# A hybrid decoder step on one Trainium2 core: work on TensorE from the first microsecond, and one gather product for two pairs of experts

## What was changed

Three things. At the start VectorE zeroes a tile `warm`, and TensorE multiplies it by itself twenty times before it waits for anything else; eight more such products stand behind the token transposes. The identity is loaded alone and first, then tokens and the first 256 columns of weight tile 0, then its other 512 columns, and only then the rest of the tables; each gets a semaphore of its own, and the first transposes wait for identity and block 0 alone.

In the experts, one gather serves two pairs: the products read both selections, 256 columns, in four parts (k = 0 to 3) of two channel chunks, alternating between TOK_A and TOK_B. `xg` doubles and moves to the end of the arena. The odd step has no gather and its turn uses TOK_B. The transposes of an even pair move into the scatter of the same step, between its two token blocks.

```diff
-        def keep_busy(pe, bank, n):
+        warm = mixT[:, 0, 0:P]
+
+        def keep_busy(pe, bank, n, tile=ident):
...
-                    pe.wait_ge(s_x, 16 * 3)
+                    pe.wait_ge(*((s_x_rest, 32) if t else (s_x, 16)))
...
-            w = wait_slot(pe, 0, m)
+            if k < 2:
+                pe.wait_ge(s_w_first, 16)
+                w = ring[:, slot_of(m), :]
+            else:
+                w = wait_slot(pe, 0, m)
...
         def moe_pos_pe(pe, L):
 
             pe.wait_ge(s_sel, L + 1)
+            pe.wait_ge(s_const, 36)
...
-                        pool.wait_ge(s_ga[L], 2 * n - 2)
+                        pool.wait_ge(s_ga[L], 4 * i)
...
+        def gather_pe(pe, L, n, k):
+
+            pe.wait_ge(s_pm[L], 6 * n + 12)
+            for c in range(2 * k, 2 * k + 2):
+                for tile in range(7):
+                    m = 3 * NSA if tile == 6 else P
+                    ins = pe.matmul(ps[:, TOK_A + k % 2, (c % 2) * 2 * P:(c % 2 + 1) * 2 * P],
+                                    xb[0:m, tile, c * P:(c + 1) * P], pm[0:m, :, tile // 3, :],
+                                    start=tile == 0, stop=tile == 6)
             ins.then_inc(s_ga[L], 1)
+
+        def turn_bank(q):
+            return TOK_B if q else WORK
...
+                if not last and q:
+                    pe.wait_ge(s_xg[L], 2 * (n + 1) + hf + 3)
+                if not last and q == 0 and hf:
+                    pe.wait_ge(s_pgtc[L], 2 * (n + 1) + 2)
...
             def first(n, q, it):
+                for k in range(4):
+                    if k == 2:
+                        turn_pe(pe, L, n, q)
+                    if k >= 2:
+                        pe.wait_ge(s_xg[L], 2 * n + k - 1)
+                    gather_pe(pe, L, n, k)
                 up_pe(pe, L, n, q, it)
+                hidden_pe(pe, L, n)
...
-            sp.dma_start(square[:, :], a["c_square"]).then_inc(s_const, 16)
-            sp.dma_start(misc[:, :], a["c_misc"]).then_inc(s_const, 16)
+            sp.dma_start(ident, a["c_square"][:, 0:P]).then_inc(s_ident, 16)
...
+            sp.dma_start(dst[:, :, 0:256], src[:, :, 0:256]).then_inc(s_w_first, 16)
+            sp.dma_start(dst[:, :, 256:768], src[:, :, 256:768]).then_inc(s_ring[0][0], 16)
+            sp.dma_start(square[:, P:3 * P], a["c_square"][:, P:3 * P]).then_inc(s_const, 16)
+            sp.dma_start(misc[:, :], a["c_misc"]).then_inc(s_const, 16)
...
         def _(pe):
-            pe.wait_ge(s_const, 36)
+            pe.wait_ge(s_pad, 1)
+            keep_busy(pe, 7, 20, warm)
+            pe.wait_ge(s_ident, 16)
             xt_pe(pe, 0)
+            keep_busy(pe, 7, 8, warm)
             ev_state_pe(pe)
```

More of the change, by code:

```diff
@@ L273, in norm_order @@
             return LN_ORDER[turn - 1] if turn else (0, 1, 2)
-        def keep_busy(pe, bank, n):
+        warm = mixT[:, 0, 0:P]
+        def keep_busy(pe, bank, n, tile=ident):
             for _ in range(n):
-                pe.matmul(ps[:, bank, 0:P], ident, ident, start=True, stop=True)
+                pe.matmul(ps[:, bank, 0:P], tile, tile, start=True, stop=True)
         def turned_block(turn, t, hf):
@@ L1422, in down_pe @@
             for hf in range(2):
-                if not last:
-                    pe.wait_ge(s_xg[L], 2 * (n + 1) + hf + 1)
+                if not last and q:
+                    pe.wait_ge(s_xg[L], 2 * (n + 1) + hf + 3)
+                if not last and q == 0 and hf:
+                    pe.wait_ge(s_pgtc[L], 2 * (n + 1) + 2)
                 for j in range(2):
@@ L1430, in down_pe, with scatter_pe @@
                 ins.then_inc(s_dn[L], 1)
-        def scatter_pe(pe, L, n, q):
-            def samples():
-                for part in range(3):
-                    for d in range(4):
-                        pe.matmul(ps[32 * d:32 * d + 32, ACC_SAMPLES, 0:256], pgt[:, q, 2 * P:NT],
-                                        yb[:, part, 256 * d:256 * d + 256], start=False, stop=False)
+        def scatter_pe(pe, L, n, q, between=None):
             pe.wait_ge(s_yc[L], 4 * n + 4)
-            samples()
+            for part in range(3):
+                for d in range(4):
+                    pe.matmul(ps[32 * d:32 * d + 32, ACC_SAMPLES, 0:256], pgt[:, q, 2 * P:NT],
+                              yb[:, part, 256 * d:256 * d + 256], start=False, stop=False)
             for t in range(2):
+                if t and between:
+                    between()
                 for part in range(3):
@@ L1444, in scatter_pe @@
                         pe.matmul(ps[:, 2 * t + hf, :], pgt[:, q, t * P:(t + 1) * P],
-                                        yb[:, part, hf * BANK:(hf + 1) * BANK], start=False,
-                                        stop=False)
+                                  yb[:, part, hf * BANK:(hf + 1) * BANK], start=False, stop=False)
         def scatter_last_pe(pe, L, n, q):
@@ L1503, in moe_pairs_act, with tokens @@
             act.wait_ge(s_disp, L + 1)
-            def tokens(n, hf):
-                act.wait_ge(s_ga[L], 2 * n + hf + 1)
-                act.activation(MO["xg"][:, 4 * hf:4 * hf + 4, :], ps[:, TOK_A + hf, :].rearrange("p (c s) -> p c s", c=4),
+            def tokens(n, k):
+                act.wait_ge(s_ga[L], 2 * n + k + 1)
+                act.activation(MO["xg"][:, :, 2 * k:2 * k + 2, :].rearrange("p q c s -> p c q s"),
+                               ps[:, TOK_A + k % 2, :].rearrange("p (c q s) -> p c q s", c=2, q=2),
                                ACT.Copy).then_inc(s_xg[L], 1)
@@ L1530, in first @@
             def first(n, q, it):
-                tokens(n, 0)
-                tokens(n, 1)
+                for k in range(4):
+                    tokens(n, k)
                 silu(n)
+                hidden(n)
             def step(n, q, it):
-                tokens(n, 0)
-                hidden(n - 1)
-                tokens(n, 1)
+                if q == 0:
+                    tokens(n, 0)
+                    tokens(n, 1)
+                    hidden(n - 1)
+                    tokens(n, 2)
+                    tokens(n, 3)
                 parts(n - 1)
                 silu(n)
+                if q == 0:
+                    hidden(n)
             def last(n, q, it):
```

77 lines of the change are left out of this document (39 added, 38 removed).

## The computation

```
proj = jnp.einsum('btd,de->bte', x, w_in)                    # layer 0, 1024 -> 1792
...
scores = jax.nn.sigmoid(jnp.einsum('nd,de->ne', xf, w_router))
gate = gate / jnp.sum(gate, -1, keepdims=True) * ROUTED_SCALE  # of the top 8
hb = jax.nn.silu(xb @ w_gate[e]) * (xb @ w_up[e])              # 1024 -> 256, per expert
y = hb @ w_down[e]                                             # 256 -> 1024
routed = jax.ops.segment_sum(y_sorted * gate_sorted[:, None], tok_sorted, num_segments=N)
shared = (jax.nn.silu(xf @ ws_gate) * (xf @ ws_up)) @ ws_down
```

## Baseline

| | us |
|---|---|
| median of three runs | 1656.67 (1651.53 to 1657.88) |
| the profiled execution, time | 1658.13 |
| its span, first to last instruction | 1656.0 |
| TensorE busy in it | 1599.0 |
| VectorE, ScalarE, GpSimd busy | 489.0, 438.2, 230.2 |

### Profiler output for the unedited kernel

One profiled execution on the slowest core, in us unless ns is written; L12 is line 12 of the kernel. 1 busy time (PEld: TensorE's weight loads), 2 busy tenths in 40 slices (PEclk: granted clock), 3 DMA queues, 4 the chain that ended last, 5 costly groups with the idle time before them and its releaser, 6 DMA issues. The chain is left out here.

```text
span 1656.0 us, 29299 instructions
## 1 busy us (share of the span) xinstructions
PE 1599.0 (97%) x11420; PEld 880.3 (53%) x11420; DVE 489.0 (30%) x1302; ACT 438.2 (26%) x848; POOL 230.2 (14%) x645
## 2 busy tenths in 40 slices
PE   7899999999999999999999989999999999999996
PEld 5664645454454544546667776645454454544542
DVE  2535722222222222223022333732222222222224
ACT  1244422222222222223012332522222222222223
POOL 0000221112111121200010300031112121121200
PEclk9889999999999999999999999999999999999998
DMA  9977999999999999957268676999999999999990
GB/s 309 313 249 262 378 392 393 367 359 370 357 375 368 358 370 356 377 222 303 93 253 289 233 262 238 397 365 397 370 361 370 356 375 369 359 369 358 375 366 30
DMA packets 105859, 540.81 MB, mean 327 GB/s; under 512 B 10773, under 2 KB 13589, under 8 KB 71636
## 3 DMA queue, kind: packets, MB, share of 16 engines
q1 hardware_dynamic: 104080, 536.82, 84.4%
q0 software_dynamic: 1664, 3.26, 0.6%
q10 hardware_dynamic: 68, 0.08, 0.0%
HBM read 535.69 MB, written 59.58 MB: 359 GB/s over the span
## 5 line engine op out<-in xcount | busy, mean ns | idle before, releaser
L1408 PE MATMUL ps<-ring,arena 128*64 128x512 f32 x2048 | 450.5, 592 | 0.0
L1408 PEld LDWEIGHTS ps<-ring,arena 128*64 128x64 f32 x2048 | 147.3, 137 | 291.0 <-issue 290.8
L1428 PE MATMUL ps<-ring,arena 128*64 128x512 f32 x1024 | 233.9, 598 | 0.9 <-ACT arena L1512 0.9
L1381 PE MATMUL ps<-arena 128*128 128x128 bf16 (+1 forms) x3584 | 223.1, 219 | 1.9 <-issue 1.1
L1381 PEld LDWEIGHTS ps<-arena 128*128 128x128 bf16 (+1 forms) x3584 | 212.2, 98 | 20.1 <-issue 3.5
L1444 PE MATMUL ps<-arena 128*128 128x512 bf16 x744 | 171.3, 380 | 0.0
L1364 POOL TENSOR_SCALAR arena<-arena 128x64 bf16<-128x64 f32 x384 | 165.5, 454 | 13.1 <-POOLq L1361 13.1
L1507 ACT ACTIVATE arena<-ps 128x512 f32<-128x512 f32 x128 | 76.5, 598 | 332.0 <-PE ps L1381 332.0
L1356 POOL COPY arena<-misc 128x64 f32 (+1 forms) x64 | 15.2, 238 | 978.4 <-POOLq L1353 807.7
L1557 DVE CAST arena<-ps 128x256 bf16<-128x256 f32 x64 | 27.2, 425 | 369.2 <-PE ps L1391 369.2
L1576 DVE TENSOR_TENSOR arena<-ps,arena 128x512 f32<-128x512 f32 x124 | 85.8, 692 | 153.9 <-ACT arena L1519 153.9
(11 more groups left out here) (325 smaller groups left out, 1278.8 us busy)
## 6 DMA issues: line engine op xcount, KB each, us to landing
ring<-in_w_exp_gate SPq DMA_DIRECT2D x128, 1024.0 KB, 8.6
ring<-in_w_exp_up SPq DMA_DIRECT2D x128, 1024.0 KB, 10.6
ring<-in_w_exp_down SPq DMA_DIRECT2D x128, 1024.0 KB, 7.2
out_dil_kv_sample<-in_cache_dil_kv SPq DMA_DIRECT2D x8, 4080.0 KB, 32.0
ring<-in_w_in_odd SPq DMA_DIRECT2D x6, 3072.0 KB, 17.3
out_dil_kv_sample<-in_cache_dil_kv SPq DMA_DIRECT2D x8, 2032.0 KB, 21.2
ring<-in_cache_dil_kv SPq DMA_DIRECT2D x4, 2048.0 KB, 9.8
ring<-in_cache_dil_kv SPq DMA_DIRECT2D x32, 256.0 KB, 9.1
```

The costliest lines, as they stand in the source:

```text
L1381: ins = pe.matmul(ps[:, TOK_A + hf, (c % 4) * P:(c % 4 + 1) * P], lhs, pm[0:m, q, k // 3, :], start=k == 0, stop=k == 6)
L1408: ins = pe.matmul(ps[64 * u:64 * u + CAP, WORK, :], MO["xg"][:, c, u * CAP:(u + 1) * CAP], w[:, c], start=c == 0, stop=c == NC - 1)
L1428: ins = pe.matmul(ps[64 * u:64 * u + CAP, TOK_A + hf, :], MO["hT"][:, j, 64 * u:64 * u + CAP], w[:, j, hf * BANK:(hf + 1) * BANK], start=j ...
```

## Forecast, written ahead of the run

TensorE's own work and the first 17 us were taken to bound the kernel. The terms, -6.6 - 6.7 + 2.6 + 0.7 + 0.8 = -9.2 us, took the median from 1656.67 to 1647.5 us, range 1641 to 1655.

## On the chip

Faster: a run takes 0.7% less time than it did.

| | before | after |
|---|---|---|
| median | 1655.14 us, 6 runs (1651.53 to 1662.46) | 1643.61 us, 6 runs (1640.08 to 1645.98) |
| profiled execution: time, span | 1658.13, 1656.0 | 1645.98, 1644.1 |

The ratio is 0.993 with a 95% interval of 0.991 to 0.9949: faster by over half a per cent. The forecast was 1647.5 with a range of 1641 to 1655.

The account below looks back on a forecast made before the run.

Parts of the forecast that it names:

- Part 1: The start, up to the first projection tile: TensorE begins earlier and at full clock, 6.6 us gained (3.5 to 7.0).
- The clock term: First projection tile: 3.1 us lost to the clock at half, which the change gains back.
- The rule weighed there: Skill rule, token transposes: not activity as a product is, so the clock would fall and the start give 3.5 us.
- Part 2: Expert loop's gather: 56 products of 256 columns at 109.1 ns replace 112 of 128, 6.7 us saved (0 to 8.2).
- All covers: New waits in the expert loop, each hidden behind other TensorE work; the transposes in the scatter with 0.8 us to spare.
- Part 3: Costs at the layers' first pairs: 2.6 us uncovered, 0.7 for layer 0's first gather, 0.8 for possible clock falls.
- 1: Start: the clock falls again or tokens or weights come late, 3.5 us instead of 6.6, 1650.6 us; chance 0.20.
- 2: Gather: the wide product saves nothing as its moving side reads two pieces, 1654.2 us; chance 0.08.
- 5: Gather: gains much more, its pace being that of products and weight loads together, 1614 us; chance 0.02.
- 3: Gather and clock: pitch of 108.3 ns and no clock fall, 2.3 us more gained, 1645.2 us; chance 0.19.
- 4: Scatter: the transposes in it wait, once in two pairs, 18 us come back, 1665.5 us; chance 0.04.
- I take it whole: From the start to the kernel's end: all 6.6 us of the start's gain reach the end.

Follow-up runs that it names:

- the two halves timed apart: The kernel before with the change's start alone: 1647.82 us, ratio 0.9951; the kernel before with the change's experts alone: 1653.35 us, ratio 0.9991.
- With fillers in attention: The changed kernel plus 29 products of the identity ahead of TensorE's longest waits in layer 0's attention: 1643.49 us, ratio to before 0.9922.
- tried from the other side: The changed kernel with the even pair's transposes ahead of both token blocks of the scatter: 1664.29 us, ratio 1.0053.

## Afterwards

### Why the prediction was right, and where it was not

| term | forecast | shown |
|---|---|---|
| start | -6.6 (3.5 + 3.1) | attention 5.9 sooner in the two profiles (3.1 + 2.8); by the means of four old and five new executions 5.2 (3.1 + 2.1) |
| wide gather | -6.7 | -5.6 (2.84 + 2.80), at 109.6 ns |
| first pairs, transposes without cover | +2.6 | +2.8 (1.38 and 1.39) |
| first gather, both selections | +0.7, layer 0 | +0.72; in layer 1 nothing in two profiles, 0.9 in four |
| clock after the layers' gaps | +0.8 | 0, it stays at 1.00 from 125 to 940 us and from 1071 to 1633 |
| not in the sum: layer 0's mixer | 0 | -4.5 in the two profiles, -2.4 in the means |

With the means, and nothing for layer 1's first gather, the right column sums to -5.2 - 5.6 + 2.8 + 0.7 - 2.4 = -9.7, beside 7.5 + 2.0 = 9.5 for the two halves timed apart and 11.5 between the medians (8.4 to 14.9 by the interval of the ratio). The forecast's -9.2 is inside; the last 2 us between 9.7 and 11.5 stay unplaced. That the sum came so near is in part luck: the terms that it has come to -7.3 in the runs, start and gather were put 2.5 us too high against 0.8 that was set aside for nothing, and a stage that was not in the sum made up the 2.4. Of the 3.9 us between the 1647.5 and the measured 1643.6, 1.5 are the base: the median of three runs that the forecast counted from was 1656.67, that of six is 1655.14.

**Part 1.** Right in what it rests on: the start was a loss of its own, in a late first tile and in a low clock, and attention moves by the same amount as the copy. Three steps of it were off. The clock term was 2.8 us in the profile that it was read from and 2.1 in the mean of four, not 3.1. "The zeros end at 7.0 us" took the rise of the clock from one execution, 3.2 us after the first work; in the nine executions with zeros in front it rose 3.1 to 6.0 us after it, and the zeros end at 7.1 to 8.5 (9.4 with 28 of them). And I put the first weights at "13.3 at the latest"; they landed at 11.0, so the eight zeros, which I had counted at 1.7 us without asking whether anything waits behind them, are a cost of 1.4 to 1.7.

The rule weighed there, that a transpose does not count as activity, has to be weighed again. In the changed kernel the clock stayed at 1.00 through the token transposes, 7.67 to 11.6, and the rival that it would fall did not come. With fillers in attention, the same start had it fall at 11.8. And where TensorE begins with transposes, without zeros, the rise came 3.2, 4.2, 4.3, 9.6 and 12.7 us after the first of them, against 3.1 to 6.0 with products. In the first three it came among the transposes, and the clock fell again about the first tile, in or right behind 2.1 to 2.3 us of idle time; in the last two it came only when the projection had run for 3.6 and 5.0 us. The Trainium skill, "TensorE: Matmul & The Clock Gate", Part 4, is thus nearer to the runs than the earlier trace rows of one execution made me believe: two of these five agree with its rule, three do not. What it costs is bounded by two rows: 1.5 us without any zeros, 1.4 in the execution with the fall.

**Part 2.** The pitch was forecast at 109.1 and is 109.6 ns: the line through both neighbours (109.8) was nearer than the middle that I took, and half a nanosecond on 1792 products is 0.9 of the 1.1 us that are missing. All covers held; the last one, of 0.8 us, was tried from the other side, and with 0.51 us too little ahead of it, by the rows, each place costs 0.67 us.

**Part 3.** 1.07 and 0.32 us in place of 1.1 and 0.2. The idle time of 1.77 us before the first gather did not lower the clock, nor did the 1.07: the 0.8 that I set aside was not needed. That the selections cost nothing in layer 1 held in the profile after, not in four others.

**The rivals.** 1 shows in single executions (a start of 15.26), not in the profile after. What was held against it, that the clock was at half only around an idle time of 2.3 us, is true of the old start alone: the same profile has 30.7 us at half between 43.88 and 173.07, where TensorE is busy for 116 of 129 us. 2 and 5 fall by the pitch. 3 came in its half without a fall of the clock. 4 did not come, and its mechanism is real. What none of them held: that the stage behind the start takes 121 to 129 us by itself, so that a profile of one execution has an uncertainty of some microseconds in a place that no edit touches. The range had taken it in through the spread of the runs, not through a cause.

**The step "I take it whole"** stands: nothing of the start was lost later. That more came is the old start's stage, 2.4 us longer in the mean and with more time at half over all executions; the cause of that is open.

### What to carry over

Before a stage's gain is read off two profiles, compare a stage that the edit does not touch: here it differed by 4.5 us between the two profiles and by 7.8 between two executions of the same program. The mean granted clock of all executions tells more than any one profile. A filler that keeps the clock up is priced by what waits behind it, so ask when the next input lands; here the loads that were issued sooner gave the gain, and the fillers took back what they had brought. When operations are moved to share a wide product, the first turn of the loop loses its cover: put the narrow form there, and count the copy that then stands last.

### What the runs showed of the hardware

- The granted clock of the same program differs from execution to execution. From the first attention transposes to the router, four executions of the old start ran 13.7, 23.9, 23.9 and 30.7 us at half, with the same instructions and nearly the same idle times (12.8 to 13.3 us); the stage grew by some 0.47 us for each us at half. The Trainium skill, "TensorE: Matmul & The Clock Gate", Part 1, says that the slow beginning of a kernel varies from run to run; the trace agrees there (3.1 to 6.0 us with products from 1.06 us on) and shows the same far behind the start.
- The clock can fall in a row of small products, though TensorE counts as busy: in the 13 profiles in which the 16 decode products of 128x32 and 32x32 (0.33 us each) stand in one row, it falls 2.4 to 4.7 us after the first of them, with no idle time over 0.2 us in the 8 us before, and stays at half for 6.8 to 10.2 us. Where they stand in three pieces it falls in the second, for 3.4. That the small products are the cause rests on this one edit.
- A bfloat16 product of 256 columns costs 109.6 ns in a row of them, one of 128 columns 56.4 and one of 512 columns 216.5: nothing is gained by width but some 1.6 ns for each product of 128 columns.
- The view of stretches shows 1.00 up to the first rise that is on record; that the first work runs at half is seen only from durations (eight transposes in 1.95 us instead of 1.04).
